# Twenty-four blocks of V rows loaded whole instead of gathered row by row, in the last stage of a hybrid decoder layer

## The chip, the cores and the metric

The kernel runs on one core of a Trainium2 chip. The metric is the device time of one execution in microseconds; lower is better. Before the change three runs took 2636.05 to 2641.52 us, with a median of 2638.97 us.

## The reference, cut to what matters

One decoder layer for 256 tokens of width 2048: sparse attention and a state-space mixer side by side, an output projection, and then a PEER layer that picks experts. Only the last part is touched by the change:

```
sc  = einsum(q, peer_keys)                  # 8 heads, 2 halves, 128 keys each
s1, i1 = top_k(sc[half 0], 16); s2, i2 = top_k(sc[half 1], 16)
eid = the 16 best of i1*128 + i2 per head   # expert number, 0 .. 16383
gate = softmax(their scores)
act = gelu(sum_d peer_u[eid] * h)           # one row of 2048 numbers of U per pick
out = sum_picks gate * act * peer_v[eid]    # one row of 2048 numbers of V per pick
```

A token has 8 heads of 16 picks, so there are 256 * 128 = 32,768 picks. Each needs a row of 8 KB from U and one from V. Everything is float32.

## The kernel before, in words

The first half of the program, up to about 1370 us, computes the mixers and the expert scores and is the same in both kernels.

The last stage works in 16 units, each 128 tokens and one head (units 0 to 7 are tokens 0 to 127, units 8 to 15 the others). A unit has 16 gathers of U and 16 of V. A gather is an indirect DMA on GpSimd's queue that brings one row per partition, 128 rows, 1 MB. U gather n (n = 16 * unit + pick; `gather_u`, L660) goes into one of 4 `u_slots`, V gather n (`gather_v`, L684) into one of 8 `v_slots`. GpSimd issues them in one fixed order: V gather n follows U gather n + 19, so that U runs about twenty gathers ahead. Before it issues into a slot, GpSimd waits until its last reader is done.

- VectorE takes each U row that landed and makes the dot product with the token's activations in one instruction (`some_dots`, L1481), which frees the slot. It also picks the experts of later units between the dots (`top_experts`), and builds from 16 values per token the `weight` matrix of a unit (`weights_of`, L1501).
- ScalarE applies gelu to the dots (`unit_gelu`, L1035) and spreads gates and gelus so that four groups of 32 tokens lie side by side.
- TensorE takes four V gathers at a time ("a V group", L1951): 16 float32 matmuls of 128x512 with a 32-column weight, four of them side by side on the four column groups of the array, accumulating into PSUM. Tokens 0 to 127 use `accA` and `accB`, the others `small` and `pair_d`. The profile shows 32 matmul records for a group, since a float32 matmul is two records.
- When the first 32 V groups are done, VectorE adds the sums to `x1` (`merge_first`, in unit 10) and the sync engine SP stores 1 MB; after the last group the other half follows in four pieces (`merge_last`, L1519).

For the last V gathers, the four `u_slots` are used as well as soon as U is through (`V_IN_U`).

## Time and profile before

| | |
|---|---|
| median of three runs | 2638.97 us |
| profiled execution: time, span | 2636.65 us, 2635.0 us |
| PE, DVE, ACT, POOL busy | 64%, 62%, 33%, 24% of the span |
| moved by the DMA engines | 774 MB, mean 294 GB/s |
| gathers | 256 of U and 256 of V, 549 MB in GpSimd's queue |

The engines are PE (TensorE matmul), PEld (its weight loads), DVE (VectorE), ACT (ScalarE), POOL (GpSimd) and SP. Times are from the start of the span. The page cuts the span into 40 slices of 65.9 us; a digit is the busy share in tenths. The last stage is the right half of these rows.

### The profile page before, as it was taken

How to read it: one execution, taken by the hardware profiler on the slowest of the kernel's cores; microseconds unless marked ns; L12 is line 12 of the kernel's file. 1: busy time of each engine (PE TensorE's matmuls, PEld its weight loads, DVE VectorE, ACT ScalarE, POOL GpSimd, SP SyncE). 2: the span in 40 equal slices, each digit the busy share in tenths (PEclk: the TensorE clock that was granted, in tenths of full speed). 3: DMA queues.
4: the chain of work that ended last, by engine and by line, in shares of the span. 5: the costliest groups of instructions: out<-in, count | busy, mean ns of one | idle time of the engine just before them, and what ended most of it. 6: DMA issues, size and time to landing. Idle time of an engine off the chain costs nothing.

```text
span 2635.0 us, 29465 instructions
## 1 busy us (share of the span) xinstructions
PE 1685.6 (64%) x9753; PEld 1260.1 (48%) x9753; DVE 1622.4 (62%) x2480; ACT 867.0 (33%) x1738; POOL 638.4 (24%) x617
## 2 busy tenths in 40 slices
PE   7899999999999999999962222322232232223225
PEld 6798878888888888978960000000000000000001
DVE  5887637766767766775686766666654444444441
ACT  4466445545545445545442022201221101111000
POOL 1000000100001001040034644443443343333332
PEclk9799999999999999999986666666666566666666
DMA  5244556665665655556589999999999999999998
GB/s 181 81 152 141 168 159 196 199 190 167 194 189 174 192 186 181 174 189 219 197 339 419 420 420 420 420 420 420 420 420 420 420 420 421 420 420 420 420 420 325
DMA packets 211420, 774.26 MB, mean 294 GB/s; under 512 B 18968, under 2 KB 54160, under 8 KB 144016
## 3 DMA queue, kind: packets, MB, share of 16 engines
q0 software_dynamic: 75584, 549.49, 50.7%
q1 hardware_dynamic: 135264, 223.61, 27.4%
q8 instruction: 38, 0.62, 0.1%
q14 instruction: 38, 0.31, 0.0%
q10 hardware_dynamic: 496, 0.23, 0.0%
HBM read 771.09 MB, written 2.16 MB: 293 GB/s over the span
## 4 chain that ended last, share of the span: by engine, by line
PE 45%; DMA 37%; DVE 9%; issue 5%; POOL 2%; ACT 1%; DVEq 0%; POOLq 0%; ACTq 0%; SPq 0%
DMA u_slots<-in_peer_u_dram,eid 32%; PE accA L1624 5%; PE accA L1626 5%; PE accA L1625 5%; DVE u_slots L1481 4%; PE accB L1624 4%; PE accB L1626 4%; PE accB L1625 4%; DMA v_slots<-in_peer_v_dram,v_eid 4%; PE accB L1618 2%; PE accB L1616 2%; PE accB L1617 2%; PE small L1634 1%; DVE w_lo L1062 1%; PE pair_d L1616 1%
## 5 line engine op out<-in xcount | busy, mean ns | idle before, releaser
L1481 DVE CUSTOM_DVE_ANT_0 u_slots<-u_slots,h 128x2048 f32<-128x2048 f32 x256 | 586.3, 2292 | 519.7 <-DMA u_slots<-in_peer_u_dram,eid 494.3
L1062 DVE TENSOR_TENSOR w_lo<-w_raw,w_hi 128x1024 fp32r<-128x1024 f32 (+1 forms) x420 | 523.3, 1256 | 291.7 <-ACT w_hi L724 290.4
L724 ACT ACTIVATE w_hi<-w_raw 128x1024 fp32r<-128x1024 f32 (+1 forms) x420 | 442.1, 1057 | 422.7 <-PE accB L1626 139.6
L660 POOL DMA_INDIRECT u_slots<-in_peer_u_dram,eid x256 | 262.0, 1023 | 780.5 <-DVE dots L1481 523.4
L1951 PE MATMUL accA<-v_slots,weight 128*32 128x512 f32 x512 | 113.7, 1038 | 482.5 <-DMA v_slots<-in_peer_v_dram,v_eid 482.5
L1951 PE MATMUL small<-v_slots,weight 128*32 128x512 f32 x496 | 111.1, 1045 | 413.4 <-DMA v_slots<-in_peer_v_dram,v_eid 413.4
L684 POOL DMA_INDIRECT v_slots<-in_peer_v_dram,v_eid x252 | 271.3, 1076 | 110.8 <-issue 82.3
L1951 PEld LDWEIGHTS accA<-v_slots,weight 128*32 128x32 f32 x512 | 21.9, 158 | 550.7 <-issue 550.7
L1951 PEld LDWEIGHTS small<-v_slots,weight 128*32 128x32 f32 x496 | 21.2, 158 | 481.5 <-issue 481.5
L1035 ACT ACTIVATE gelu_s<-dots 32x4 f32<-32x4 f32 x256 | 52.9, 207 | 589.0 <-DVE dots L1481 586.1
L1616 PE MATMUL accB<-act_hi,w_hi 128*128 128x256 f32 x512 | 145.1, 283 | 2.1 <-ACT ya L890 1.1
L1624 PE MATMUL accA<-w_hi,act_hi 128*128 128x512 f32 x352 | 141.2, 401 | 7.1 <-DVE w_lo L1062 3.6
L1617 PE MATMUL accB<-act_lo,w_hi 128*128 128x256 f32 x512 | 144.8, 283 | 0.0
L1618 PE MATMUL accB<-act_hi,w_lo 128*128 128x256 f32 x512 | 144.8, 283 | 0.0
L1626 PE MATMUL accA<-w_hi,act_lo 128*128 128x512 f32 x352 | 138.2, 393 | 0.0
L1625 PE MATMUL accA<-w_lo,act_hi 128*128 128x512 f32 x352 | 137.9, 392 | 0.0
L1624 PE MATMUL accB<-w_hi,act_hi 128*128 128x512 f32 (+1 forms) x352 | 137.6, 391 | 0.0
L1626 PE MATMUL accB<-w_hi,act_lo 128*128 128x512 f32 (+1 forms) x352 | 135.7, 386 | 0.0
L1625 PE MATMUL accB<-w_lo,act_hi 128*128 128x512 f32 (+1 forms) x352 | 135.6, 385 | 0.0
L629 POOL TENSOR_TENSOR y_skip<-x_tok,per_head_g 128x512 f32<-128x512 f32 x16 | 24.2, 1528 | 423.7 <-ACT x_tok L937 423.7
L978 ACT ACTIVATE gate<-pair_v,g_max 128x16 f32<-128x16 f32 x16 | 4.9, 308 | 305.0 <-DVE g_max L1450 304.8
L1616 PEld LDWEIGHTS accB<-act_hi,w_hi 128*128 128x128 f32 x512 | 98.2, 192 | 3.1 <-DVE w_lo L1062 1.4
(370 smaller groups left out, 3829.6 us busy)
## 6 DMA issues: line engine op xcount, KB each, us to landing
w_raw<-in_w_in_dram SPq DMA_DIRECT2D x168, 512.0 KB, 3.7
w_raw<-in_w_in_dram SPq DMA_DIRECT2D x128, 256.0 KB, 3.1
w_raw<-in_w_o_ssm_dram SPq DMA_DIRECT2D x64, 512.0 KB, 3.8
w_raw<-in_w_o_attn_dram SPq DMA_DIRECT2D x32, 512.0 KB, 4.5
w_raw<-in_w_out_dram SPq DMA_DIRECT2D x32, 512.0 KB, 4.4
w_raw<-in_w_peer_q_dram SPq DMA_DIRECT2D x32, 512.0 KB, 4.6
cum_row<-cum_dram POOLq DMA_DIRECT2D x8, 1024.0 KB, 7.5
w_raw<-in_w_uq_dram SPq DMA_DIRECT2D x8, 512.0 KB, 5.4
```

The source lines that it names most:

```text
L660: pool.indirect_dma_start(u_slots[:, n % U_RING, :], None, peer_u[0], bass.IndirectOffsetOnAxis(ap=eid[:, u, k:k + 1], axis=0)).then_inc(u ...
L684: pool.indirect_dma_start(v_slot(n), None, peer_v[0], bass.IndirectOffsetOnAxis(ap=v_eid[:, u, m // 4, m % 4:m % 4 + 1], axis=0)).then_inc ...
L724: act.activation(w_hi[:, slot, :, 0:w], w_raw[:, slot, :, 0:w], ACT.Copy).then_inc(hi_split, 1)
L1062: dve.tensor_tensor(w_lo[:, slot, :, 0:w], w_raw[:, slot, :, 0:w], w_hi[:, slot, :, 0:w].bitcast(F32), ALU.subtract).then_inc(lo_split, 1)
L1481: dve.tensor_tensor_reduce(slot, slot, h2[:, u // PH, :], 1.0, 0.0, ALU.mult, ALU.add, dots[:, u % 2, k:k + 1]).then_inc(u_free, 1)
L1616: pe.matmul(o, wh, ah, start=start and c % 2 == 0, stop=False, skip_group_check=True)
L1617: pe.matmul(o, wh, al, start=False, stop=False, skip_group_check=True)
L1618: ins = pe.matmul(o, wl, ah, start=False, stop=stop, skip_group_check=True)
L1624: pe.matmul(o, ah, wh, start=start, stop=False)
L1625: pe.matmul(o, ah, wl, start=False, stop=False)
L1626: ins = pe.matmul(o, al, wh, start=False, stop=stop)
L1951: ins = pe.matmul(ps[g * GROUP:(g + 1) * GROUP, c % 2, :], weight[:, u % 2, q, g, :], v_slot(n + g)[:, c * BANK:(c + 1) * BANK], start=h = ...
```

## The change

Experts are numbered 128 * first key + second key. A block is the 128 experts of one first key. The changed kernel treats the blocks of first keys 104 to 127 (24 blocks, 3072 experts) apart.

- A V gather from number 8 on gets a bound: a row whose expert number is above 104 * 128 - 1 is left out (`bounds_check`, `oob_is_err=False`), and what stood in that partition stays. Its weight is zero: `gm` is the gate times (first key < 104).
- The 24 blocks are loaded whole, 1 MB each, by SP into the four `u_slots` once U is through with them, and multiplied for all 256 tokens: `dense_half` is 4 matmuls 128x512 with a weight of 128 columns `dense_w` (experts of the block by 128 tokens), two halves per block.
- `dense_w` is built on the chip. For 16 tokens (a "lot"; 16 lots) VectorE makes a one-hot of the second key (128x2048) and a one-hot of the first key times gate times gelu (two instructions of 128x384), TensorE multiplies the two for each token (16 matmuls 128x24, `lot_shares`), and ScalarE copies the result out of PSUM. For this the picks of 128 tokens are turned by three transposes (`turn_picks`). Lots 0 to 7 (tokens 0 to 127) are made in units 11 to 14; lots 8 to 15 need all dots and come after the last U row.
- The order of the gathers: up to V gather 131 as before. Then four U gathers follow each V gather, until U is through; 100 V gathers (156 to 255) come after it. In that time U has eight slots (from U gather 152 on, four of the eight `v_slots` too) and V has four; afterwards V has eight.
- `accA` and `accB` are emptied at the end of unit 10 as before, then used for the picks, the lots and, at the end, for the dense sums of tokens 0 to 127, which are merged and stored at the very end.

From the expert numbers that the reference's own inputs give, 6360 of the 32,768 picks (19.4%) fall in the 24 blocks.

GpSimd's order shows it. Before, U and V alternate, and the last rows of V also use `u_slots`:

```order
L660 DMA u_slots<-in_peer_u_dram,eid 128x2048
L684 DMA v_slots<-in_peer_v_dram,v_eid 128x2048
L684 DMA u_slots<-in_peer_v_dram,v_eid 128x2048
L684 DMA v_slots<-in_peer_v_dram,v_eid 128x2048
L684 DMA u_slots<-in_peer_v_dram,v_eid 128x2048
L684 DMA v_slots<-in_peer_v_dram,v_eid 128x2048 x12
```

The U gather in the first of these rows, with one V row behind it, is U's last; 236 V gathers are issued ahead of that U gather. The changed kernel on the same queue, from the late part of the four-to-one stretch to its end:

```order
L754 DMA v_slots<-in_peer_v_dram,v_eid 128x2048
L729 DMA u_slots<-in_peer_u_dram,eid 128x2048
L729 DMA v_slots<-in_peer_u_dram,eid 128x2048 x3
L754 DMA v_slots<-in_peer_v_dram,v_eid 128x2048
L729 DMA v_slots<-in_peer_u_dram,eid 128x2048
L729 DMA u_slots<-in_peer_u_dram,eid 128x2048 x4
L729 DMA v_slots<-in_peer_u_dram,eid 128x2048 x4
L754 DMA v_slots<-in_peer_v_dram,v_eid 128x2048 x100
```

A V gather now stands between four U gathers, and the last hundred V gathers stand alone behind U.

TensorE's queue, before: V groups and nothing else, to the end (two rows are one group):

```order
L1951 MATMUL small<-v_slots,weight 32x512 x8
L1951 MATMUL pair_d<-v_slots,weight 32x512 x8
L1951 MATMUL small<-u_slots,weight 32x512 x8
L1951 MATMUL pair_d<-u_slots,weight 32x512 x8
L1951 MATMUL small<-v_slots,weight 32x512 x8
```

The same queue in the changed kernel, from the group of V gathers 156 to 159, which is the first one behind U's end; `first`, `gelu_t` and `second` are the picks that are turned, L2098 is a lot:

```order
L2128 MATMUL small<-v_slots,weight 32x512 x8
L2128 MATMUL pair_d<-v_slots,weight 32x512 x8
L1775 MATMUL accA<-ident,first 128x128
L1775 MATMUL accA<-ident,gelu_t 128x128
L1775 MATMUL accA<-ident,second 128x128
L2098 MATMUL accA<-one_first,one_second_159 128x24 x16
L2098 MATMUL accA<-one_first,one_second_160 128x24 x16
L2128 MATMUL small<-v_slots,weight 32x512 x8
L2128 MATMUL pair_d<-v_slots,weight 32x512 x8
```

Eight lots stand in the queue now, with three V groups between the pairs. Behind the last pair come V groups and dense halves in turn:

```order
L2128 MATMUL small<-v_slots,weight 32x512 x8
L2128 MATMUL pair_d<-v_slots,weight 32x512 x8
L2110 MATMUL accA<-u_slots,dense_w 128x512 x2
L2110 MATMUL accB<-u_slots,dense_w 128x512 x2
L2110 MATMUL small<-u_slots,dense_w 128x512 x2
L2110 MATMUL pair_d<-u_slots,dense_w 128x512 x2
L2128 MATMUL small<-v_slots,weight 32x512 x8
L2128 MATMUL pair_d<-v_slots,weight 32x512 x8
```

There are 20 groups and 48 halves from here on, and one group is last.

The diff, cut to its core:

```
+DENSE = 24
+LOT = 16
...
+        U_WIDE = 152
+        V_LATE = 156
+        def u_slot(n):
+            return v_slots[:, n % 8, :] if n >= U_WIDE and n % 8 >= 4 else u_slots[:, n % 4, :]
...
@sync
+            for b in range(DENSE):
+                if b < 4:
+                    sp.wait_ge(u_free, PK * UNITS - 8 + b + 1)
+                else:
+                    sp.wait_ge(vd_free, b - 3)
+                sp.dma_start(u_slots[:, b % 4, :], peer_v[0, (FIRST_DENSE + b) * NK:(FIRST_DENSE + b + 1) * NK, :]
+                             ).then_inc(vd_landed[b % 4], 16)
             sp.wait_ge(merged, 2)
             sp.dma_start(out[0, 0:P, :], x1[:, 0, :]).then_inc(stored, 16)
...
@gpsimd, gather_v
-                    pool.wait_ge(v_free, v_group_in(v_ring(n) - V_RING) + 1)
+                    pool.wait_ge(v_free, (n - (4 if V_LAST + 4 <= n < V_LATE + 4 else V_RING)) // 4 + 1)
...
+                                        bounds_check=LAST_GATHERED if n >= V_RING else NK * NK - 1, oob_is_err=False
                                         ).then_inc(v_landing(n)[0], 16)
...
+                elif n < V_LATE:
+                    ahead = V_LAST + 4 + LEAD + 4 * (n - V_LAST - 3)
+                else:
+                    ahead = PK * UNITS
...
@scalar, unit_gelu
+                act.activation(gelu_t[:, u, :], dots[:, u % 2, :], ACT.Gelu)
...
@vector
+                dve.scalar_tensor_tensor(gm[:, n, :], first[:, n, :], float(FIRST_DENSE), gate[:, n, :], ALU.is_lt,
+                                         ALU.mult).then_inc(scaled, len(units))
...
+            def lot_ones(j):
+                lot = slice(j * LOT, (j + 1) * LOT)
+                dve.wait_ge(picks_turned, j // LOTS_T + 1)
+                if j >= 2:
+                    dve.wait_ge(g_full, j - 1)
+                o = one_first[:, j % 2, :, :]
+                steps.mark(dve.tensor_tensor(o, iota[:, FIRST_DENSE:NK].unsqueeze(1).broadcast_to([P, LOT, DENSE]),
+                                             picks_t[:, 0, lot].unsqueeze(2).broadcast_to([P, LOT, DENSE]), ALU.is_equal))
+                dve.tensor_tensor(one_second[j % 2][:, :, :], iota[:, :].unsqueeze(1).broadcast_to([P, LOT, NK]),
+                                  picks_t[:, 2, lot].unsqueeze(2).broadcast_to([P, LOT, NK]), ALU.is_equal)
+                steps.wait()
+                dve.tensor_tensor(o, o, picks_t[:, 1, lot].unsqueeze(2).broadcast_to([P, LOT, DENSE]),
+                                  ALU.mult).then_inc(ones_ready, 1)
...
@tensor
+            def lot_shares(j):
+                pe.wait_ge(ones_ready, j + 1)
+                if j >= 2:
+                    pe.wait_ge(g_taken, j - 1)
+                for i in range(LOT):
+                    ins = pe.matmul(A[:, j % 2, i * DENSE:(i + 1) * DENSE], one_second[j % 2][:, i, :],
+                                    one_first[:, j % 2, i, :], start=True, stop=True)
+                ins.then_inc(g_full, 1)
+            def dense_half(i):
+                b, t = i // 2, i % 2
+                if i == 0:
+                    pe.wait_ge(g_taken, LOTS)
+                if t == 0:
+                    pe.wait_ge(vd_landed[b % 4], (b // 4 + 1) * 16)
+                for c in range(4):
+                    ins = pe.matmul(((A, B), (small, pair_d))[t][c // 2][:, c % 2, :], dense_w[:, b, t * P:(t + 1) * P],
+                                    u_slots[:, b % 4, c * BANK:(c + 1) * BANK],
+                                    start=t == 0 and b == 0, stop=t == 0 and b == DENSE - 1)
...
+            groups = (PK * UNITS - 4 - late) // 4
+            for i in range(groups):
+                v_group(late + 4 * i)
+                for k in range(2 * DENSE * i // groups, 2 * DENSE * (i + 1) // groups):
+                    dense_half(k)
+            v_group(PK * UNITS - 4)
```

## Rows read from the trace of the kernel before

**Rows 1.** The page: busy tenths in 40 slices of the span, and the chain by line.

```profile
PE   7899999999999999999962222322232232223225
PEclk9799999999999999999986666666666566666666
DMA  5244556665665655556589999999999999999998
DMA u_slots<-in_peer_u_dram,eid 32%; PE accA L1624 5%; PE accA L1626 5%; PE accA L1625 5%; DVE u_slots L1481 4%; PE accB L1624 4%; PE accB L1626 4%; PE accB L1625 4%; DMA v_slots<-in_peer_v_dram,v_eid 4%; PE accB L1618 2%; PE accB L1616 2%; PE accB L1617 2%; PE small L1634 1%; DVE w_lo L1062 1%; PE pair_d L1616 1%
```

**Rows 2.** Windows: stretch, length, busy PE, PEld, DVE, ACT, POOL; clock; DMA; GB/s.

```profile
1500.00:1600.00 100.00, 28.04 (x160) 7.10 (x160) 63.17 (x118) 16.88 (x72) 47.11 (x42) 0.64 1.01 420
2200.00:2300.00 100.00, 28.14 (x160) 7.16 (x160) 47.02 (x43) 6.61 (x32) 37.86 (x40) 0.64 1.01 420
```

**Rows 3.** Timeline of VectorE and GpSimd: start, duration, line, tiles, idle before.

```profile
2208.96 2.29 DVE L1481 CUSTOM_DVE_ANT_0 u_slots<-u_slots,h 128x2048 f32<-128x2048 f32 x1 [2.68 <-DMA u_slots<-in_peer_u_dram,eid]
2212.06 0.95 POOL L660 DMA_INDIRECT u_slots<-in_peer_u_dram,eid  x1 [2.78 <-DVE dots L1481]
2213.95 2.29 DVE L1481 CUSTOM_DVE_ANT_0 u_slots<-u_slots,h 128x2048 f32<-128x2048 f32 x1 [2.69 <-DMA u_slots<-in_peer_u_dram,eid]
```

**Rows 4.** Timeline of the same stretch: a V group and the gather behind it.

```profile
2211.57 3.64 PE L1951 MATMUL small<-v_slots,weight 128*32 128x512 f32 x16 [13.76 <-DMA v_slots<-in_peer_v_dram,v_eid]
2214.95 3.07 PE L1951 MATMUL pair_d<-v_slots,weight 128*32 128x512 f32 x16
2218.86 0.95 POOL L684 DMA_INDIRECT v_slots<-in_peer_v_dram,v_eid  x1 [0.86 <-PE pair_d L1951]
```

**Rows 5.** Timeline of weight loads: two quarters of one pass of a late V group.

```profile
2597.75 0.14 PEld L1951 LDWEIGHTS small<-u_slots,weight 128*32 128x32 f32 x4 [0.29 <-issue]
2598.18 0.14 PEld L1951 LDWEIGHTS small<-u_slots,weight 128*32 128x32 f32 x4 [0.29 <-issue]
```

**Rows 6.** Timeline: the last dot, its gelus, the last weight matrix.

```profile
2574.07 2.29 DVE L1481 CUSTOM_DVE_ANT_0 u_slots<-u_slots,h 128x2048 f32<-128x2048 f32 x1 [2.69 <-DMA u_slots<-in_peer_u_dram,eid]
2576.41 3.48 ACT L1035 ACTIVATE gelu_s<-dots 32x4 f32<-32x4 f32 x16 [72.81 <-DVE dots L1481]
2580.20 0.69 DVE L1501 TENSOR_TENSOR weight<-block_ident,share_s 128x512 f32<-128x512 f32 x1
```

**Rows 7.** Timeline of TensorE: matmuls with 128-column weights; last, the loads by line.

```profile
282.81 0.60 PE L1750 MATMUL accA<-prob_t,kv_raw 128*128 128x256 f32 x2
283.24 0.38 PE L1751 MATMUL accA<-prob_t,kv_raw 128*128 128x128 f32 x2
434.11 0.39 PE L1846 MATMUL pair_d<-x_dt,mix_t 128*128 128x64 f32 x2
434.33 0.39 PE L1847 MATMUL pair_d<-x_dt,mix_t 128*128 128x64 f32 x2
799.74 0.39 PE L1625 MATMUL accA<-w_lo,act_hi 128*128 128x512 f32 x1
799.97 0.39 PE L1626 MATMUL accA<-w_hi,act_lo 128*128 128x512 f32 x1
L1625 PEld LDWEIGHTS accA<-w_lo,act_hi 128*128 128x128 f32 x352 | 66.8, 190 | 13.1
```

**Rows 8.** Groups by line: VectorE on 512, 1024 and 2048 elements (mean ns).

```profile
L1501 DVE TENSOR_TENSOR weight<-block_ident,share_s 128x512 f32<-128x512 f32 x16 | 11.1, 692 | 1.6
L1386 DVE TENSOR_TENSOR yb<-yb,accA 128x1024 f32<-128x1024 f32 x16 | 19.4, 1211 | 0.0
L1544 DVE SCALAR_TENSOR_TENSOR h<-x,rstd,gain 128x2048 f32<-128x2048 f32 x2 | 4.7, 2348 | 0.0
```

**Rows 9.** Timeline of the end; then an issue of the store of 1 MB.

```profile
2628.39 4.31 SPq L561 DMA_DIRECT2D out_dram<-x  x4
2629.06 2.53 PE L1951 MATMUL pair_d<-v_slots,weight 128*32 128x512 f32 x16
out_dram<-x SPq DMA_DIRECT2D x1, 1024.0 KB, 8.9
```

More of the change, by code:

```diff
@@ L1025, in spread_gates @@
                 if u >= 2:
[L1026 removed]
+                    act.wait_ge(shared, u - 1)
                 for lanes, tokens, g, picks in spread_blocks():
[L1028 removed]
+                    act.activation(gm_s[lanes, u % 2, :, g], gm[tokens, u, picks], ACT.Copy)
             def unit_gelu(u):
@@ new lines, in v_group @@
+            def v_group(n):
+                u, q = n // PK, n % PK // 4
+                t, h = u // PH, u % PH
+                if q == 0:
+                    pe.wait_ge(weighed, u + 1)
+                for g in range(4):
+                    pe.wait_ge(*v_landing(n + g))
+                for c in range(4):
+                    ps = ((A, B), (small, pair_d))[t][c // 2]
+                    for g in range(4):
+                        ins = pe.matmul(ps[g * GROUP:(g + 1) * GROUP, c % 2, :], weight[:, u % 2, q, g, :],
+                                        v_slot(n + g)[:, c * BANK:(c + 1) * BANK],
+                                        start=h == 0 and q == 0, stop=h == PH - 1 and q == 3)
+                    if n == PK * UNITS - 4:
+                        ins.then_inc(summed, 1)
+                if n < PK * UNITS - 4:
+                    ins.then_inc(v_free, 1)
```

243 lines of the change are left out of this document (169 added, 74 removed).

## The prediction

> **What bounds the kernel now.** I read the busy slices first. The right half of the page shows DMA at nine tenths or more while PE is at two or three, and the chain of waits has its largest share, 32% of the span, in the U gathers [rows 1]. Then the windows: at 1500 us as at 2200 us the DMA engines are busy for the whole stretch and move 420 GB/s, while VectorE falls from 63 to 47 us of 100 and TensorE stands at 28 with a granted clock of 0.64, between its levels of 1.2 and 2.4 GHz [rows 2]. So the last stage is bound by bytes. The timeline gives the price: two dots start at 2208.96 and 2213.95 us, and between them one U and one V gather pass, so a gather of 1 MB costs 4.99 / 2 = 2.494 us [rows 3]. VectorE waits 2.7 us before each dot. Whatever takes bytes out ahead of the last U row pulls U's end forward by 2.494 us per MB; the change also puts much work behind U's end, and that stretch has to be priced on its own.
>
> **The change part by part.**
>
> *Rows left out, up to U's end.* Now 236 V gathers precede the last U gather: 256 + 236 = 492 gathers, and the last dot ends at 2574.07 + 2.29 = 2576.4 us [rows 6]. In the changed order 156 V gathers precede it. The first 8 are full; of the other 148 * 128 = 18,944 rows the reference's inputs leave 15,299, so they weigh 119.5 gathers. Together 256 + 8 + 119.5 = 383.5. The difference is 108.5 gathers, 270.6 us: U would end at 2305.8 us if the DMA engines stayed as full as now and a row left out cost nothing. The trace has no such row; its bounds are 0 and a full row's price (rival four). I take 0, since bytes are what the queue is full of [rows 2].
>
> *Unequal engines.* The full engines [rows 2] each take a fixed sixteenth of a gather, eight rows, as long as all rows are there. When rows drop out at random, the shares differ, and a gather has landed when its last share has. If an engine always serves the same partitions, I count on the picks (sixteen sets of eight partitions, V gathers 8 to 155) that the heaviest set keeps 991 rows and the mean 956: 35 rows, 4.4 gathers, 11 us. With finite rings it can be a few more; if rows are dealt out evenly it is 0. I take 10 in a range of 0 to 16.
>
> The Trainium skill ("DMA: Bandwidth & Descriptors", section "The descriptor swizzle") says that each engine's write descriptors target a fixed set of eight partitions. By that rule the loss is the 11 us or more; without it, 0. No row before tells them apart, since every gather there is full.
>
> *Four U to one V.* VectorE's load per unit is 16 dots, which can follow each other every 2.29 us [rows 3], plus two lots of one-hots (below, 3.5 us each) and about 1.5 us of weights: 45 us against 16 * 2.494 + 4 * 2.01 = 48 us of DMA, so it keeps up, narrowly. V's four slots are the tight place. When the fourth V of a group has landed, four U gathers (10.0 us) are still queued behind it; TensorE needs 2211.57 to 2218.02 = 6.45 us for the group and GpSimd's next gather starts 0.84 us later and takes 0.95 [rows 4], 8.2 us in all, to which landing and first byte add some 2 to 4 us that the rows don't split. So DMA runs dry for 0 to 2.3 us per group in 6 groups. With the pauses of VectorE during lots I take 13 us for this stretch, bounds 0 and 20. U's last dot ends at 2305.8 + 10 + 13 = 2329 us.
>
> *Lots 8 to 15, now on the path.* After the last dot: one gelu of 16 columns and the 16 spread ones (0.3 + 3.5 us [rows 6]), share and value products 0.6, three transposes and one ScalarE copy about 1.2, and the one-hots of the first lot. VectorE takes 0.69 us for 512, 1.21 for 1024 and 2.35 for 2048 elements [rows 8], so a lot is 2.3 + 2 * 0.56 = 3.5 us. That is 9 us before the first lot's matmul. A lot on TensorE is 16 float32 matmuls whose 128-column weights set the pace: 434.11 to 434.33 = 0.22 us each for 64 columns [rows 7], 3.6 us per lot, 28.6 for eight. Three V groups stand between them, each between 3.4 (below) and 6.45 us; I take 4.5. The clock starts low, which costs some 4 us, and 2 us go for the last copy and semaphores. Sum: 9 + 29 + 13.5 + 6 = 57 us.
>
> *Groups and dense halves.* At full clock a V group is 8 passes of 0.43 us [rows 5], 3.43 us. A dense matmul of 512 columns I price from the float32 one of 256: 282.81 to 283.24 = 0.43 us [rows 7], doubled 0.86; a half is 3.45 us. Then 48 * 3.45 + 20 * 3.43 = 166 + 69 = 234 us, if TensorE never waits. Does DMA keep up? From U's end it has 100 V gathers (10,256 rows, 80.1 gathers) and 24 blocks: 104 gathers, 260 us, against 57 + 234 = 291 us on TensorE. During the lots the rings let 20 V gathers and 4 blocks pass, 20 gathers or 50 us. After that 84 gathers, 210 us, stand against 234. TensorE becomes the bound in the last stretch, with a tenth to spare; I add 4 us of waiting.
>
> *The end.* Now the last matmul ends at 2631.6 and the span at 2635.0, 3.4 us [rows 9]. The merge of tokens 0 to 127 (two instructions of 1.2 us [rows 8]) and their store of 1 MB, 8.9 us to landing [rows 9], move behind the last dense half of these tokens, some 7 us ahead of the last matmul. I take 7 us instead of 3.4.
>
> *Hidden.* The extra instructions in gates and ids, and lots 0 to 7 on TensorE (29 us of four units) and ScalarE, stand beside waits for DMA. The merge in unit 10 stays.
>
> *Sum.* 2329 + 57 + 234 + 4 + 7 = 2631 us of span, against 2635. The profiled execution lies 1.65 us above its span and the median 2.3 above that: 2635, rounded to 2636 us. Nearly all of what the bytes give is paid back in the stretch behind U's end: before, it lasts 59 us, now about 302.
>
> **The rivals.**
>
> *One, even shares.* Rows are dealt out evenly and V's ring costs little: no 10, 6 instead of 13, and groups between the lots at full clock (3 less). 2636 - 20 = 2616; with less, up to 2626. For it: up to twelve gathers are in flight, which smooths much. Against: V has four slots for a third of the time.
>
> *Two, weight loads in the open.* If the 384 loads of dense weights don't overlap the matmul before them, each adds its 128 columns at 2.4 GHz, 0.053 us: 20 us, 2656. Against it: the 512-column matmuls at 799.74 and 799.97 us follow each other every 0.23 us, while their columns alone take 0.213; a load shows as 190 ns, yet only 0.015 us are added [rows 7].
>
> The Trainium skill ("TensorE: Matmul & The Clock Gate", section "The mechanism") states that LDWEIGHTS overlaps in-flight matmuls only when the row group differs, which would make this rival the forecast. The trace disagrees by the 0.015 us above.
>
> *Three, the other side: the lots and the last stretch run at 1.2 GHz.* The lots need 3.5 us of VectorE for 3.6 us of TensorE, one waits for the other each time, and waits are where the clock is at 0.64 now [rows 2]. If the clock stays low through the lots, they cost 29 us more and the groups 6: 2671. Each fifth of the dense stretch at the low level adds 47 us more. It decides as soon as DMA's step (4 V rows at 0.80 and 1.2 blocks, 4.4 gathers, 11.0 us) is longer than TensorE's 11.7, so that pauses appear; a tenth slower DMA is enough. For full clock speaks that PE in the left half, busy throughout, is at nine tenths or more [rows 1].
>
> *Four, rows left out are not free.* At full price, 28.5 gathers ahead of U's end cost 71 us more: 2707.
>
> **How the numbers follow.** The forecast has 0.47, with a range of its own of 2626 to 2647; even shares 0.27 (2612 to 2627); open weight loads 0.05; low clock 0.15 (2650 to 2700); priced rows 0.06. This kernel's runs tell a difference from none at about 0.2%, 5.3 us: faster is below 2633.7, slower above 2644.2. The forecast gives 0.16 faster, 0.21 the same, 0.10 slower; even shares 0.25 faster and 0.02 the same; the others 0.26 slower. Faster 0.41, same 0.23, slower 0.36. The range of eight in ten runs from 2610 to 2666.
>
> **What would show it.** The last dot at 2315 to 2340 us; a first dense matmul about 60 us later; TensorE busy over nine tenths at full clock from there on, in steps of about 11.7 us; the store of 1 MB among the last things; GpSimd's gathers with about 103 rows' bytes in V. Wrong it would be if V gathers landed as slowly as full ones, if the dots in the first half of the stage came much faster or slower than every 4.5 us, or if TensorE waited for blocks or rows behind the first dense half.

## The result, and the profile after

The changed kernel takes 2671.66 us (median of 4 runs, 2667.64 to 2677.42); the kernel before, beside it, 2639.08. The ratio is 1.0126, interval 1.0104 to 1.0148: slower by 33 us, and 5.7 us above the top of the predicted range. The profiled execution took 2670.2 us with a span of 2668.6.

The same rows of the page as in [rows 1], and the bytes moved:

```profile
PE   7899999999999999999942232323331324279999
...
PEclk9799999999999999999986666666666555569999
DMA  5244556665566566565799999999999999968997
GB/s 180 84 149 137 174 178 182 196 188 183 167 196 189 164 189 200 169 222 185 260 340 403 414 416 420 402 417 403 414 417 376 403 391 379 415 250 309 387 378 298
```

The left half is unchanged. At the right end TensorE is now busy at full clock in four slices, as forecast. In front of them DMA has a hole, 6 tenths and 250 GB/s, in the slice of the late lots, and in the slices ahead of that, the four-to-one stretch, it is now and then below 400 GB/s. Windows of the last stage, columns as in [rows 2]:

```profile
1400.00:2000.00 600.00, 180.60 (x1004) 45.28 (x1008) 411.53 (x745) 124.80 (x545) 404.68 (x256) 0.63 1.01 412
2000.00:2300.00 300.00, 86.01 (x447) 59.53 (x439) 240.52 (x220) 44.27 (x207) 229.37 (x117) 0.55 0.98 389
2300.00:2342.00 42.00, 6.42 (x32) 1.61 (x32) 27.66 (x25) 0.73 (x5) 25.37 (x16) 0.54 1.02 422
2342.00:2416.00 74.00, 64.18 (x391) 46.28 (x395) 26.73 (x27) 6.63 (x22) 23.48 (x17) 0.66 0.64 232
2416.00:2500.00 84.00, 84.00 (x352) 30.62 (x351) 1.39 (x2) 0.47 (x1) 27.99 (x28) 0.97 0.90 354
2500.00:2665.00 165.00, 162.64 (x705) 61.26 (x704) 5.80 (x7) 0.00 (x0) 47.98 (x48) 1.00 0.89 349
```

The last column gives the account. Against the 420 GB/s of [rows 2], DMA loses 11 us in the first stretch (600 * (1 - 412/420)), 22 in the second, none up to U's end, 33 in the lots, 13 and 28 behind them: 107 us. Before, it loses some 13, all in its last 56 us (322 GB/s). The change takes 50.7 MB out of GpSimd's queue (549.5 to 498.8 MB) and adds 25.2 MB of blocks: 25.5 MB net, 61 us. So 107 - 13 - 61 = 33 us slower, which is what the two spans differ by (33.6). The bytes went as planned; what DMA fell short of 420 GB/s is more than was saved. This is a balance, not yet a cause: in its last two rows TensorE is busy all the time, and DMA moves less because it has to wait for it.

The last dots and SP's first four blocks, timeline of VectorE and SyncE (compare [rows 6]):

```profile
2313.87 9.04 SPq L620 DMA_DIRECT2D u_slots<-in_peer_v_dram  x4
...
2325.23 2.29 DVE L1578 CUSTOM_DVE_ANT_0 v_slots<-v_slots,h 128x2048 f32<-128x2048 f32 x1 [2.67 <-DMA v_slots<-in_peer_u_dram,eid]
...
2330.19 2.29 DVE L1578 CUSTOM_DVE_ANT_0 v_slots<-v_slots,h 128x2048 f32<-128x2048 f32 x1 [2.66 <-DMA v_slots<-in_peer_u_dram,eid]
...
2338.90 2.29 DVE L1578 CUSTOM_DVE_ANT_0 v_slots<-v_slots,h 128x2048 f32<-128x2048 f32 x1 [1.44 <-DMA v_slots<-in_peer_u_dram,eid]
```

U ends at 2341.2, not 2329. As soon as SP has issued the blocks, dots come every 4.96 us instead of about 2.5: the four blocks share the DMA engines with U's last rows.

TensorE's timeline behind U's end, from group 156 to the first dense matmul:

```profile
2347.98 3.64 PE L2128 MATMUL small<-v_slots,weight 128*32 128x512 f32 x16 [34.88 <-DMA v_slots<-in_peer_v_dram,v_eid]
...
2354.16 0.33 PE L1775 MATMUL accA<-ident,first 128*128 128x128 f32 x1
...
2358.55 13.85 PE L2098 MATMUL accA<-one_first,one_second 128*128 128x24 f32 x64 [3.84 <-DVE one_first L1631]
2372.33 3.64 PE L2128 MATMUL small<-v_slots,weight 128*32 128x512 f32 x16
...
2378.28 8.67 PE L2098 MATMUL accA<-one_first,one_second 128*128 128x24 f32 x64
...
2392.38 9.07 PE L2098 MATMUL accA<-one_first,one_second 128*128 128x24 f32 x64
...
2406.47 9.47 PE L2098 MATMUL accA<-one_first,one_second 128*128 128x24 f32 x64
2415.87 3.64 PE L2128 MATMUL small<-v_slots,weight 128*32 128x512 f32 x16
...
2422.23 1.98 PE L2110 MATMUL accA<-u_slots,dense_w 128*128 128x512 f32 x4
```

Group 156 waits for V rows until 2347.98, and the transposes of the picks stand behind it. Then a pair of lots (64 records, 32 matmuls) takes 13.85 us, then 8.7 to 9.5, where 7.2 were priced; the groups between take 5.1 to 6.0. The granted clock, in three windows (the first pair, and the third pair in two pieces; columns as in [rows 2]):

```profile
2358.50:2365.00 6.50, 6.45 (x31) 6.45 (x31) 3.13 (x3) 0.00 (x0) 4.23 (x3) 0.50 0.90 308
2392.30:2397.00 4.70, 4.70 (x46) 4.62 (x42) 0.76 (x2) 0.49 (x1) 3.01 (x3) 1.00 0.42 115
2397.00:2401.30 4.30, 4.30 (x25) 4.30 (x24) 2.47 (x2) 0.00 (x0) 2.59 (x1) 0.58 0.93 339
```

The first pair runs at 0.50, the lower level, at 6.50 / 31 = 0.21 us a record. The third starts at 1.00, with 0.10 us a record, and falls to 0.58 in its second half, although TensorE does not wait. From the last dot to group 172 it is 74.7 us instead of 57. From there on 249.2 us pass to the last matmul, instead of 238, and 3.6 to the end.

The sum in the prediction was a span of 2631. It came out at 2668.6: U's end +12.2, late lots +17.7, groups and dense halves +11.2 (with their waiting), the end -3.4.

### The profile page after: what moved, and what is told of

Read it like the earlier page. It is cut to its first block and busy times, and to the rows that moved or that the text cites. A ratio compares the mean times of both kernels' runs of the same rounds, so it can differ in the third digit from the quotient of the medians.

```text
span 2668.6 us, 31675 instructions
## 1 busy us (share of the span) xinstructions
PE 1909.1 (72%) x10655; PEld 1412.3 (53%) x10655; DVE 1674.4 (63%) x2541; ACT 877.1 (33%) x1772; POOL 897.9 (34%) x617
## 3 DMA queue, kind: packets, MB, share of 16 engines
q0 software_dynamic: 75584, 498.81, 46.8%
## 5 line engine op out<-in xcount | busy, mean ns | idle before, releaser
L1578 DVE CUSTOM_DVE_ANT_0 u_slots<-u_slots,h 128x2048 f32<-128x2048 f32 x204 | 466.1, 2290 | 223.4 <-DMA u_slots<-in_peer_u_dram,eid 210.0
L754 POOL DMA_INDIRECT v_slots<-in_peer_v_dram,v_eid x256 | 360.3, 1408 | 303.2 <-PE pair_d L2128 214.6
L729 POOL DMA_INDIRECT u_slots<-in_peer_u_dram,eid x204 | 327.8, 1607 | 354.4 <-DVE dots L1578 164.6
L2128 PE MATMUL small<-v_slots,weight 128*32 128x512 f32 x512 | 81.8, 768 | 205.5 <-DMA v_slots<-in_peer_v_dram,v_eid 205.5
L1578 DVE CUSTOM_DVE_ANT_0 v_slots<-v_slots,h 128x2048 f32<-128x2048 f32 x52 | 118.4, 2292 | 40.5 <-DMA v_slots<-in_peer_u_dram,eid 39.9
L2098 PE MATMUL accA<-one_first,one_second 128*128 128x24 f32 x512 | 92.9, 346 | 40.6 <-DVE one_first L1631 40.6
```

What stands on the lines that cost most here:

```text
L729: pool.indirect_dma_start(u_slot(n), None, peer_u[0], bass.IndirectOffsetOnAxis(ap=eid[:, n // PK, n % PK:n % PK + 1], axis=0)).then_inc(u ...
L754: pool.indirect_dma_start(v_slot(n), None, peer_v[0], bass.IndirectOffsetOnAxis(ap=v_eid[:, u, m // 4, m % 4:m % 4 + 1], axis=0), bounds_c ...
L1578: dve.tensor_tensor_reduce(slot, slot, h2[:, u // PH, :], 1.0, 0.0, ALU.mult, ALU.add, dots[:, u % 2, k:k + 1]).then_inc(u_free, 1)
L2098: ins = pe.matmul(A[:, j % 2, i * DENSE:(i + 1) * DENSE], one_second[j % 2][:, i, :], one_first[:, j % 2, i, :], start=True, stop=True)
L2128: ins = pe.matmul(ps[g * GROUP:(g + 1) * GROUP, c % 2, :], weight[:, u % 2, q, g, :], v_slot(n + g)[:, c * BANK:(c + 1) * BANK], start=h = ...
```

## Experiments

In what follows "ratio" is to the kernel before, timed beside each; its median lay between 2636.8 and 2639.1, so a difference in us between two changed kernels is good to some 2 or 3. A trace is one execution: with edits only behind U's end, the last dot starts at 2341.9 and 2337.1 instead of 2338.9, so such a moment is good to some 3 us as well.

### What a row left out costs, and who carries it

Not the layer but a small kernel: seven stages of 32 gathers of V rows into eight slots, each stage with another set of partitions left out by the bound.

```
idx = base + (16384 where the partition is left out), 7 patterns
pool.indirect_dma_start(slots[:, n % 8, :], None, peer_v[0], idx[s][:, k], bounds_check=16383, oob_is_err=False)
```

> Not the layer: a kernel that only gathers V rows on GpSimd's queue, 32 gathers in each of seven stages, eight in flight, with rows left out by the bound in another pattern in each stage; its output is no layer output. Stages: (0) all 128 rows moved; (1) every second row left out; (2) partitions 64 to 127 left out; (3) all left out; (4) only partitions 0-3 and 32-35 moved; (5) only partitions 0-7 moved; (6) 24 of 128 left out, spread over the partitions. Theory A (a row left out costs its DMA engine about 0.09 us, read from the equal packet counts and the shares of the queue before and after): stage 0 about 2.49 us per gather, stage 1 about 1.6, stage 6 about 2.16. Rival B (it costs nothing): stage 1 at 1.25 to 1.3 us, stage 6 at 2.03. For the split over the engines: if an engine always serves four neighbouring partitions and the four that are 32 further on, stage 4 needs about 2.5 us per gather (one engine moves all eight rows) and stage 2 about 2.5, stage 5 about 1.3; if rows are dealt out evenly over the engines, stages 2, 4 and 5 all need about 1.3, GpSimd's own pace.

Windows of the seven stages, in the order: all rows; every second partition left out; partitions 64 to 127 left out; all left out; only 0-3 and 32-35 moved; only 0-7 moved; 24 of 128 left out at changing places. Columns: VectorE, GpSimd, clock, DMA, GB/s.

```profile
25.00:95.00 70.00, 0.00 (x0) 31.73 (x32) 1.00 0.98 406
108.00:150.00 42.00, 0.00 (x0) 31.21 (x32) 1.00 0.93 359
165.00:235.00 70.00, 0.00 (x0) 24.77 (x26) 1.00 0.52 213
250.00:275.00 25.00, 0.00 (x0) 19.17 (x20) 1.00 0.05 0
285.00:360.00 75.00, 0.00 (x0) 29.82 (x31) 1.00 0.09 27
370.00:395.00 25.00, 0.00 (x0) 19.21 (x20) 1.00 0.17 51
405.00:470.00 65.00, 0.00 (x0) 33.05 (x34) 1.00 0.89 361
```

With all rows left out the DMA share is 0.05: a row left out costs some 0.01 us of an engine (0.05 * 16 * 1.29 / 128), where a row costs 0.31. So rows left out are all but free, as taken; the 0.09 us of theory A are not there. But the stages from first issue to the next stage's first are 84.2 us with all rows, 83.4 with half of them (64 to 127 left out, share 0.52), and 82.7 with only eight partitions, 0-3 and 32-35, at 27 GB/s: one engine carries those eight, and a stage lasts as long as its busiest engine. With only 0-7 moved, four rows each on two engines, it is 46 us, near GpSimd's own pace (1.29 us per gather with all rows left out). The Trainium skill ("DMA: Bandwidth & Descriptors", section "The descriptor swizzle") names just these sets, {0-3, 32-35} for the first engine and so on; these stages agree with it. With 24 rows of 128 left out at changing places a gather takes 0.82 of a full one, 0.8125 if shares were even.

The same on the kernel, every row moved:

```
-  bounds_check=LAST_GATHERED if n >= V_RING else NK * NK - 1, oob_is_err=False
+  bounds_check=NK * NK - 1, oob_is_err=False
```

> One edit in the changed kernel: the bound is 16383, so every V row is moved (the weights of the rows of the 24 blocks stay zero, the sums are the same). 148 V gathers before U's end get back 28.5 gathers of rows. Theory A (a row left out costs about 0.09 us of its engine and the engines are unequal): U's end comes 45 to 55 us later. Rival B (rows left out are free and evenly spread): 71 us later. The stretch behind U's end is bound by TensorE for both, but with full rows DMA needs 124 gathers, 309 us, so it gets 10 to 30 us longer too: about 2735 us in all by A, 2755 by B.

It took 2738.76 us, ratio 1.038 (1.036 to 1.040), 67 us more than with the bound; the last dot starts at 2394.99, 56.1 later. Windows:

```profile
1400.00:2000.00 600.00, 163.96 (x928) 41.45 (x928) 387.81 (x723) 118.08 (x512) 278.64 (x240) 0.63 1.01 421
2000.00:2300.00 300.00, 80.87 (x419) 47.96 (x419) 218.88 (x199) 43.38 (x205) 193.22 (x114) 0.55 0.98 398
```

The 28.5 gathers' rows are worth 71.1 us of bytes at 2.494 and gave 56.1 up to U's end. With all rows moved the first stretch is back at 421 GB/s, which is 13 of the missing 15 us. The rows left out themselves, at 0.01 us each, are worth some 2 us. For the rest unequal engines are what the small kernel leaves as a reason; they were not tried alone. The result is near theory A's 2735, of whose two reasons only this one is left.

### U's end

Two edits, each alone. First blocks only when U is through:

```
-                    sp.wait_ge(u_free, PK * UNITS - 8 + b + 1)
+                    sp.wait_ge(u_free, PK * UNITS)
```

> One edit in the changed kernel: SP issues the first four blocks only when all 256 U rows are through, not when their slots come free. Theory A (the first blocks share the DMA engines with the last U rows and with the V rows 156 to 159, of which the last five dots at a distance of 5 us and the 28 us from issue to landing tell): the last dot ends 7 to 9 us earlier, at 2332 to 2334 us, the group of V gathers 156 to 159 is multiplied 10 us earlier, the whole is 10 to 16 us shorter, about 2657 us. Rival B (the 4:1 stretch is late because V's four slots stall GpSimd and the lots stall VectorE): the last dot moves by less than 2 us and the time stays within 4 us of 2671.

2664.37 us, ratio 1.0096 (1.0076 to 1.0116), 7.3 less than the changed kernel, between the two theories (the intervals of the two ratios just overlap). The last dot is 6.1 us earlier, and the dots keep their 2.49 us to the end (2.29 and a wait of 0.20):

```profile
2332.77 2.29 DVE L1578 CUSTOM_DVE_ANT_0 v_slots<-v_slots,h 128x2048 f32<-128x2048 f32 x1 [0.20 <-DMA v_slots<-in_peer_u_dram,eid]
```

And the four-to-one stretch with the U rows of a cycle as 2, 2, 2, 10 behind its four V rows instead of four each, so that ten U rows (25 us) instead of four cover the wait for V's slots:

```
-                    ahead = V_LAST + 4 + LEAD + 4 * (n - V_LAST - 3)
+                    m = n - V_LAST - 4
+                    ahead = V_LAST + 8 + LEAD + 16 * (m // 4) + 2 * (m % 4)
```

> One edit in the changed kernel: in the four-to-one stretch the 16 U gathers of a group of four V gathers stand 2, 2, 2 and 10 behind them, not 4, 4, 4, 4, so that ten U gathers (25 us) cover the wait for V's four slots in place of four (10 us). Theory A (GpSimd's wait for the slots lets DMA run dry): the last dot ends 8 to 12 us earlier and the whole is about 10 us shorter, 2661 us. Rival B (the stretch is slow because of the blocks that SP loads at its end, rows left out that cost time, and VectorE's lots): the last dot moves by less than 3 us, the time stays at 2668 to 2674.

2657.64 us, ratio 1.0070 (1.0051 to 1.0088), 14 less; the last dot is 9.2 us earlier, at 2329.65, as theory A has it. One window line, 2000 to 2300 us:

```profile
2000.00:2300.00 300.00, 96.13 (x483) 65.37 (x483) 249.84 (x229) 44.29 (x207) 245.68 (x125) 0.57 1.00 413
```

DMA is at 413 GB/s instead of 389 there. Both losses were real, and both reach the end.

### What binds behind U's end

Group 156 behind the transposes and the first two lots:

```
-            v_group(V_LATE)
             turn_picks(1)
-            late = V_LATE + 4
+            late = V_LATE
```

> One edit in the changed kernel's TensorE queue: the transposes of the second half's picks and the first two late lots stand ahead of the group of V gathers 156 to 159, not behind it. Theory A (the late lots wait for that group, which is released at 2348 us and takes 6.4 us at the low clock): the transposes come at 2345 to 2346 us instead of 2354, the first dense half 5 to 9 us earlier, the whole about 2664 us. Rival B (the lots are paced by their own low clock and by VectorE, the group must be multiplied anyway): less than 2 us.

2669.92 us, 1.7 less, within what the runs tell apart. The picks are turned at 2348.28 instead of 2354.16, but the first dense half starts at 2418.77 instead of 2422.23, and one group more, 22 instead of 21, is left to do behind the lots: the group is only paid for later (rival B).

Dense halves with one of their four matmuls (three quarters of each half's columns are left out):

```
-                for c in range(4):
+                for c in range(1):
```

> The dense halves do one matmul of four, so three quarters of the columns lack the dense sums in the output; all loads, lots and waits stay. Theory A (behind U's end TensorE is the bound): 144 of 192 matmuls of 0.88 us go, 127 us of TensorE; then the rows decide, 104 gathers from 2339 us plus what DMA idles in the lots, 2625 to 2640 us in all. Rival B (DMA binds the last stretch as well, since the blocks share the engines with the gathers): above 2655 us.

2663.17 us, only 8.5 less, with 48 * 2.56 = 123 us less work for TensorE (rival B). A window:

```profile
2480.00:2600.00 120.00, 71.58 (x352) 21.61 (x356) 1.39 (x2) 0.00 (x0) 36.53 (x37) 0.76 0.97 392
```

A group in it, timeline of TensorE:

```profile
2488.11 3.22 PE L2128 MATMUL small<-v_slots,weight 128*32 128x512 f32 x16 [11.68 <-DMA v_slots<-in_peer_v_dram,v_eid]
```

The groups wait for V rows, DMA is busy 0.97 of the time. From the first group behind the lots (2413.4) to the last matmul (2650) it is still 237 us, against 249, in a profiled execution that is 7 us below the median. So with half of TensorE's work gone the rows hold the stretch nearly as long.

Sixteen blocks instead of 24:

```
-DENSE = 24
+DENSE = 16
```

> One number: 16 blocks instead of 24. Theory A (the stretch behind U's end is bound by TensorE): 16 halves less, 56 us less there; rows of 8 blocks come back ahead of U's end, 9.6 gathers, 20 to 24 us later; DMA behind U's end has 87 + 16 gathers, so 2630 to 2645 us in all. Rival B (rows moved decide): 8 blocks fewer move 8 gathers more in all, 20 us longer than the changed kernel, 2690 us.

2669.53 us, 2 less, which neither theory had: the last dot starts 23 us later (2362.1). TensorE has 56 us less to do behind it, but from the first dense half to the last matmul it is only 21 us less, 221.5 instead of 242.8.

### The edits together, and the balance of blocks and groups

The three edits (first blocks, 2-2-2-10, group 156 later) in one kernel:

> The three edits together: blocks issued only when U is through, four-to-one stretch as 2, 2, 2, 10, and the picks and first late lots ahead of the group of 156. If they are separate losses (13 us by the order, 7 us by the hold, 5 to 9 us by the turn): 2640 to 2647 us. If the first two are one and the same loss: 2650 to 2656.

2646.05 us, ratio 1.0030 (1.0018 to 1.0041), as for separate losses. Last dot at 2317.96, 20.9 earlier than in the changed kernel. That leaves 70 us of lots with DMA half idle:

```profile
2340.00:2400.00 60.00, 60.00 (x347) 39.26 (x348) 16.75 (x16) 3.44 (x7) 17.35 (x16) 0.70 0.52 186
```

Next, a V group behind each of lots 8 to 12, which frees V's slots earlier, with 24, 20 and 16 blocks:

```
-                if j % 2 and j < LOTS - 1:
+                if j < LOTS - 3:
```

> The three edits of the run before, and a V group behind each of lots 8 to 12 (five groups among the lots instead of three; one of them only moves). Theory D: in the lots (2325 to 2395 us in the run before) DMA idles, 230 GB/s at 0.61, because V's slots stay full; two groups more free eight slots, so it moves 8 V rows (6.4 MB, some 15 us of its time) earlier, and what is left for the last stretch shrinks by as much: 2636 to 2641 us (2646 in the run before). Theory T: the last stretch of that run is TensorE's, 48 halves of 3.53 us and 21 groups of 3.57 us are 244 of its 245.5 us; a group in the lots costs 5 to 6 us at the low clock instead of 3.57, so the time stays at 2644 to 2651 us, with fewer bytes a second in the last stretch.

> The same with 20 blocks instead of 24: the 20 have some 5,300 picks instead of 6,360, so about 4 gathers' bytes go back ahead of U's end (10 us) and as many bytes as that behind it stand against 4 blocks less. Theory T (TensorE's halves bind the last stretch): 8 halves less are 28 us, U's end is 10 us later: 2625 to 2631 us. Theory D (DMA binds it; its bytes in the whole stage are nearly the same, 1 MB more): no gain, 2640 to 2650 us.

> The same with 16 blocks. Theory T: again 28 us less on TensorE and 10 us later at U's end, 2608 to 2615 us. Theory D: DMA binds, the sum of bytes is about what it was, and only the idle time in the lots could shrink: 2636 to 2650 us. Where both bind in turn, the step from 20 to 16 gives less than that from 24 to 20, and the time stays at 2622 to 2632 us.

2641.22 us (1.0005 to 1.0027 of before), 2639.14 (0.9996 to 1.0014) and 2646.0 (1.0016 to 1.0037). DMA is fuller in the lots (327 GB/s between 2325 and 2395 with 24 blocks, 302 between 2341 and 2420 with 20, instead of 230), yet from the turned picks to the first dense half it is about 80 us, since two more groups stand there and, with 24 and 20 blocks, two of them wait some 3 us for their rows. Theory D holds for all three to within 1 us, theory T for none: with 20 and 16 blocks U ends 15.7 and 20.1 us later, and what TensorE saves behind it turns into waits for rows.

The lots of these runs show something on the clock as well. With 24 blocks, timeline of TensorE, and windows of a single lot and of the last three:

```profile
2362.80 3.75 PE L2099 MATMUL accA<-one_first,one_second 128*128 128x24 f32 x32
...
2382.95 18.38 PE L2099 MATMUL accA<-one_first,one_second 128*128 128x24 f32 x96
```

```profile
2362.80:2366.50 3.70, 3.70 (x39) 3.67 (x35) 0.00 (x0) 0.00 (x0) 2.12 (x3) 1.00 0.41 115
...
2387.00:2401.20 14.20, 14.20 (x68) 14.20 (x67) 4.43 (x5) 0.98 (x2) 1.91 (x2) 0.50 0.58 219
```

Four lots that stand alone between groups take 3.75 us each at a clock of 1.00, close to the 3.6 of the prediction. The last three, one behind the other, take 18.4 us, most of it at 0.50. With 20 blocks it is the same, 3.75 four times and then 15.4.

Three groups among the lots with 20 blocks, and then TensorE kept busy ahead of the lots by matmuls that nobody reads:

```
+            pe.wait_ge(u_free, PK * UNITS - 8)
+            warm(80)     # 80 x pe.matmul(B[:, 1, 0:P], ident[:, :], ident[:, :], start=True, stop=True)
             turn_picks(1)
+            warm(10)
```

> The three edits (first blocks only when U is through, other U to V rows in the four-to-one stretch, first lots ahead of the first group) with 20 blocks and three groups among the lots. Theory T (TensorE's work behind U's end binds): U's end some 15 us later than with 24 blocks and the same edits (2334.7 for the last dot, as in the run before with 20 blocks), 70 us to the first dense half, then 40 halves of 3.53 and 21 groups of 3.57 are 216 us and 6 us of end: a span of 2629, 2631 us. Theory D (DMA binds behind U's end): its bytes there are those of 80 gathers and 20 blocks, 100 gathers of 2.494 us, 250 us, of which the lots stretch lets about 35 pass idle: 2337 + 285 + 6, a span of 2628; both theories agree here, and the run is for a version that beats the kernel before (2638): 2628 to 2636 us.

> The three edits with 24 blocks (2646 us), and TensorE kept busy ahead of the late lots by 90 matmuls of 128 columns that nobody reads: 80 in its wait before the picks are turned, 10 in its wait before lot 8. Theory C (the lots are long because TensorE's clock is low, which the idle 38 us ahead of them cause): the first pair of lots takes 7.5 us instead of 13.9, a group among them 3.6 instead of 6.5, the first dense half starts 45 to 58 us after the picks are turned instead of 70, and the time is 2631 to 2640 us if TensorE's work binds behind it. Theory W (the lots wait for VectorE and ScalarE, the clock only shows that): the first pair takes 11 us or more, the stretch stays at 65 to 75 us, and the time at 2644 to 2648 us or, if the matmuls run late, a few us more.

> The same 90 matmuls with 20 blocks and three groups among the lots. Theory C: some 12 to 20 us less in the lots than the same kernel without them, of which what DMA allows reaches the end: 2615 to 2628 us. Theory W: no change against the same kernel without them (within 3 us). If DMA binds behind U's end, the lots get shorter and the groups behind them wait for V rows instead: less than 5 us of gain.

2649.05 us (1.0032 to 1.0059), against 2628 to 2636 expected: the first dense half starts at 2411.9, as forecast, but 237 us pass behind it instead of 216, with groups waiting for V rows (DMA at 0.92 and 0.95). With the extra matmuls 2640.71 (24 blocks) and 2646.18 (20), 5.3 and 2.9 less. The stretch from the picks to the first dense half is 67.3 us instead of 70.3: the idle time ahead of the lots is not what makes them long. By the length of the stretch theory C falls; the 2640.7 is neither theory's. The run with 24 blocks shows more. Windows of the first pair of lots and of two pieces of the second:

```profile
2327.20:2338.00 10.80, 10.80 (x65) 10.75 (x64) 6.33 (x6) 0.49 (x1) 0.00 (x0) 0.65 0.90 376
2343.00:2345.00 2.00, 2.00 (x19) 2.00 (x19) 0.00 (x0) 0.00 (x0) 1.00 (x1) 1.00 0.00 0
2349.00:2352.50 3.50, 3.50 (x19) 3.45 (x19) 1.01 (x2) 0.00 (x0) 1.41 (x1) 0.50 0.95 321
```

The extra matmuls and the second pair, timeline of TensorE:

```profile
2298.94 20.16 PE L2148 MATMUL accB<-ident 128*128 128x128 f32 x160 [14.34 <-DVE dots L1579]
...
2342.92 9.64 PE L2099 MATMUL accA<-one_first,one_second 128*128 128x24 f32 x64
```

TensorE is busy all through both pairs of lots. The mean clock of the first pair, 0.65, is no level of its own: the clock goes between its levels of 1.2 and 2.4 GHz (0.50 and 1.00) within a pair, as the two pieces of the second pair show, while the dense halves behind run at 1.00 (between 2390 and 2420 us). The weight loads fill the lots (10.75 of 10.80 us).

The Trainium skill ("TensorE: Matmul & The Clock Gate", section "HAM oscillation — how this bites in real kernels") puts a clock that falls again and again down to waits for the next rows between bursts of matmuls. That doesn't account for this trace: the second pair follows a group without a wait, starts at 1.00, and is at 0.50 from 2349 us on with TensorE busy.

### Half the work in a lot

One-hots in the type that TensorE takes in one pass (32 records for a pair of lots instead of 64; gate times gelu is rounded to it):

```
-    one_second = [sb("one_second0", [P, LOT, NK])]
+    one_second = [sb("one_second0", [P, LOT, NK], F32R)]
-    one_first = sb("one_first", [P, 2, LOT, DENSE])
+    one_first = sb("one_first", [P, 2, LOT, DENSE], F32R)
```

> The three edits with 24 blocks (2646 us, 70.3 us from the turned picks to the first dense half), and the one-hots of the lots stored in the type that TensorE takes in one pass instead of two (as the projections of the first half do); the gate times gelu is rounded to that type. Nothing else changes, so a lot has half the weight loads: 1.9 us at the full clock, 3.5 at the low one, instead of 3.75 and 7. Theory L (the lots themselves, at the low clock, make the stretch long, and TensorE's work binds to the end): a pair of lots takes 7 us, VectorE's 3.4 us per lot being next, the stretch 48 to 56 us, and all of it reaches the end: 2624 to 2634 us. Theory D (DMA binds behind it all the same): the stretch gets as much shorter, the groups behind the first dense half wait for V rows, and the time falls by less than 8 us: 2638 to 2646 us.

> The same one-pass lots with 20 blocks and three groups among the lots (2649 us with two-pass lots, 71 us from the turned picks to the first dense half, DMA at 0.92 to 0.95 behind it). Theory L: 14 to 20 us less, 2629 to 2635 us. Theory D: DMA is closer to its limit here than with 24 blocks, so the gain is smaller than there, 4 to 12 us: 2637 to 2645 us.

> One-pass lots with 24 blocks and a V group behind each of lots 8 to 12 (2641 us with two-pass lots, 82 us from the turned picks to the first dense half). Theory L: eight lots at VectorE's 3.4 us and six groups beside them, 55 to 62 us, and 2618 to 2628 us. Theory D: V rows for these groups come at 8 to 9 us per group, so the five groups set the pace, 60 to 70 us, and 2628 to 2636 us.

> The changed kernel with one-pass lots and nothing else (2671.7 us, 68.1 us from the turned picks to the first dense half). With the three edits the same step gave 23.6 us. Theory S (the terms add up, TensorE's work behind U's end binds there too): 20 to 24 us less, 2647 to 2652 us. Theory B (behind U's end DMA and TensorE bind in turn: without the three edits fewer V rows and blocks have landed by the first dense half, so that DMA takes over): the lots get 18 to 24 us shorter all the same, but the stretch behind the first dense half gets longer, and the time falls by 5 to 14 us, 2657 to 2667 us.

With the three edits and 24 blocks 2622.48 us, ratio 0.9949 (0.9936 to 0.9963): 23.6 less than with two-pass lots, and 0.5% below the kernel before. With 20 blocks 2626.0 (0.9941 to 0.9969), 23.1 less; with five groups among the lots 2631.91 (0.9975 to 0.9993), 9.3 less, its groups waiting up to 6.8 us for V rows. The changed kernel with one-pass lots alone: 2650.41 (1.0026 to 1.0053), 21.3 less. TensorE's timeline of the first of these:

```profile
2322.02 0.48 PE L1776 MATMUL accA<-ident,first 128*128 128x128 f32 x1 [38.53 <-DVE gelu_t L1618]
...
2326.77 7.00 PE L2099 MATMUL accA<-one_first,one_second 128*128 128x24 f32 x32 [3.84 <-DVE one_first L1632]
...
2361.13 3.74 PE L2099 MATMUL accA<-one_first,one_second 128*128 128x24 f32 x32
...
2372.10 1.98 PE L2111 MATMUL accA<-u_slots,dense_w 128*128 128x512 f32 x4
```

Windows of the same run, lots and dense halves:

```profile
2325.00:2372.00 47.00, 43.03 (x256) 25.04 (x256) 24.65 (x24) 3.92 (x8) 17.85 (x12) 0.67 0.82 306
...
2400.00:2500.00 100.00, 98.22 (x434) 36.98 (x436) 1.39 (x2) 0.00 (x0) 31.89 (x32) 1.00 0.98 394
2500.00:2616.00 116.00, 116.00 (x504) 43.35 (x500) 3.45 (x4) 0.00 (x0) 35.85 (x36) 1.00 0.89 346
```

The picks to the first dense half are 50.1 us instead of 70.3, DMA runs at 306 GB/s in the lots (230 between 2325 and 2395 in the two-pass kernel), and the stretch behind is not longer: 246 us. The time won reaches the end, whole, with 24 blocks and with 20, and without the other edits too (theories L and S); only with five groups among the lots V's rows set the pace (theory D). The two gains with three groups (times just below theory L's ranges) are even 3 to 4 us above the 20.2 and 19.0 us by which the lots' stretch got shorter; with 24 blocks 2.3 of that is an earlier last dot, which the edit does not touch.

## Why the prediction was wrong, by its steps

The sum was right in its bytes and wrong in what stands behind and around U's end: the late lots above all, then the four-to-one stretch, then the groups. (The sum itself gives 2635; the 2636 is a slip of 1 us.)

**What bounds the kernel, and the bytes: right.** The packet bytes fell as the counts of rows had it, and the 61 us that they are worth are in the account above.

**Rows left out, taken at 0: right.** [rows 2] could not show it; the small kernel does, and rival four is out, as is rival one with its even shares.

**Unequal engines, 10 us (0 to 16): right, low by up to 5.** The run with every row moved leaves 15 us, some 2 of them for the rows left out themselves.

**Four U to one V, 13 us (0 to 20): mis-sized.** Behind the ideal 2305.8 U's last dot ends 35.4 us late. With two edits, 20.9 of these go; the 14.5 that are left are about what the run with every row moved showed. The 20.9 are just above the upper bound. The dry spells were counted as at most 2.3 us per group, and the blocks that SP loads between U's last eight rows were not counted at all, although the wait on `u_free` in the diff lets them start there: the run that holds them back is 7.3 us shorter.

**The late lots, 57 us: the step that failed most, by 17.7.** It has two parts. Group 156 stands in the order ahead of the transposes; its wait for rows and its 6.2 us made it 17.4 us from the last dot to the first lot, where 9 were priced without it (+8.4). With the group moved behind, it is 8.8. And the lots were priced at full clock with 4 us for a cold start: eight lots are 40.8 us instead of 28.6, three groups 16.5 instead of 13.5, against 6 us set aside (+9.2). This is rival three, which had 0.15: its low clock in the lots is there, but for part of the time, and costs 15 us (12.2 in the lots, 3.0 in the groups) where it had 35. What I had given as its reason, waits for VectorE, is not needed for it: the clock falls also where no wait is. Its 2671 us is met by luck, with the other terms' help. The price was right where the clock is at 1.00 (3.75 us a lot). It came from a stretch at full clock [rows 7] (0.22 us), and I carried it into one whose clock no row before shows; [rows 2] have only 0.64, where TensorE does little.

**Groups and dense halves, 234 + 4: mis-sized by 11.** There are 21 groups behind the lots and I summed 20 (3.6 us); with group 156, two of the 25 groups behind U's end were in no term. A half is 3.53 us, not 3.45 (3.8), a group 3.57, not 3.43 (2.9), the first is at low clock (2.8); waits are 2 instead of 4. These are read from rows, not tried one by one. Rival two, open weight loads, is out: a half follows the one before it in 3.53 us.

**DMA with a tenth to spare, 210 us against 234: wrong.** With TensorE's work cut by half, the stretch still lasts 237. I had divided bytes by the rate of full gathers, but DMA was at 368 GB/s in it there, not 420. That the last hundred V gathers have rows left out too, so that their busiest engine sets the pace, would explain it in part: with every row moved DMA is at 412 GB/s between 2480 and 2600 us, against 392 with a quarter of the halves' work. No run tried it alone. TensorE binds at 249 with DMA close behind. Hence, as long as the lots were long, seven kernels with the three edits that move work between the two (16, 20 or 24 blocks, three or five groups, TensorE kept busy) ended within 2639 and 2649 us.

**The end, 7 us: 3.6.** The merge of the first tokens is through at 2660.4 and their store issued at 2660.45, before the last group starts at 2661.4.

What stays open: why the granted clock falls in the lots although TensorE is busy. The runs tell that no wait is needed for it, that single lots between groups run at 1.00, that several in a row fall to 0.50, and that half the passes give the time back; what it is in the lots, they don't tell apart.

## What to carry to other kernels

Price work that moves onto the path at the clock that the nearest stretch of the same kind and density was granted, and look at what stands ahead of it in its queue: here eight lots of small matmuls took 41 us where 29 were priced at full clock, a group that nobody had counted stood ahead of them (8 us), and halving the lots' passes took 21 to 24 us off the kernel as long as rows did not set the pace. Rows left out of a gather are free only for the DMA engine that would have moved them; the busiest engine sets the pace, so count its rows, in every stretch. Bytes saved are worth nothing in a stretch in which slots, not bytes, hold the transfers back: add up bytes times rate over the whole stage before and after, and the difference is the time lost.

## What the hardware showed unexpectedly

- GpSimd's issue of a gather, 0.95 us in [rows 3], takes 1.4 to 2.1 us on average in the changed kernel's groups by line. Between 2000 and 2300 us 117 issues take 229 us; with the 0.30 us between two of them GpSimd is at work for some 264 of the 300 us, close to being a limit of its own there, which no run tried. A full DMA is not the reason: before, at 420 GB/s in the same window, 120 issues take 116 us. An issue that stands beside a long VectorE instruction ends 0.8 us after it, here at 2112.22, after a dot that ends at 2111.40 (timeline of VectorE and GpSimd):

```profile
2109.11 2.29 DVE L1578 CUSTOM_DVE_ANT_0 u_slots<-u_slots,h 128x2048 f32<-128x2048 f32 x1
...
2110.31 1.91 POOL L729 DMA_INDIRECT v_slots<-in_peer_u_dram,eid  x1 [0.30 <-issue]
```

All 91 issues of that window that take over 1.3 us end so, 0.75 to 0.9 us after a VectorE instruction of more than 2 us; between 2420 and 2600 us, where VectorE has next to nothing to do, none of 60 takes that long. So a denser VectorE slows the issue of gathers.

- A row left out still counts as packets: 75,584 in GpSimd's queue before and after, with 549.5 and 498.8 MB.
